# A transformer layer with 16 experts on one core: routed rows found set by set, and two weight chunks loaded earlier

## What was changed

- DVE chooses the latents, finds their places and their rows, and only then chooses the context's. Before, both choices came first, then the rows of context, then those of latents. The rows of each set have their own transposition on PE, their own copy and their own semaphore count, and the first expert's fetch of a set starts with that set's rows. Its rows are turned, scaled and multiplied set by set too: the first gate product runs over the sets outside and over the eight steps of depth inside.
- Two of the 16 slots lie in room that is free early (`early`), and are loaded once the second branch's first half and the last turned rows of the merge are through. The fourth gate chunk of the modulation is loaded with the other three, ahead of the last chunk of the out product. The store of `x_r` to `x1_dram` is split into column halves, the first one behind `out0`.
- Buffers move accordingly; the turned rows for the router (`x2_t`) are two tensors.
- PE's two middle groups of experts are written out. The other engines keep their loop.
- The first scatter waits for the whole store of x1; the last expert's product with its gate waits for the scatters, whose buffer it now overlaps.

The diff, cut to its core:

```diff
-        gate2 = at("gate2", 8192, [P, D])
+        gate2 = at("gate2", 61440, [P, D])
...
-                    at("raw_gate3", RING, [P, CH])]
+                    at("raw_gate3", 8192, [P, CH])]
...
-        extra = [at(f"extra{n}", o, [P, CH]) for n, o in enumerate((RING + 8192, RING + 16384, 122880, 131072, RING, 12288,
-                                                                    20480, 28672, 77824, 86016, 40960, 49152))]
+        early = [at(f"early{n}", o, [P, CH]) for n, o in enumerate((73728, 133120))]
+        late = [at(f"late{n}", o, [P, CH]) for n, o in enumerate((RING, RING + 8192, RING + 16384, 122880, 8192, 16384, 24576,
+                                                                 32768, 40960, 49152))]
...
         def expert_chunk(c):
             s = c % ESLOT
-            w = raw[:, (NCH + s) % NRAW, :] if s < NRAW else extra[s - NRAW]
+            w = early[s] if s < 2 else raw[:, (NCH + s - 2) % NRAW, :] if s < 2 + NRAW else late[s - 2 - NRAW]
...
                 if n == CHUNK["gemm", 14, 1]:
                     sp.wait_ge(s_half, gemm_half(11, 3) + 1)
-                    for q in range(3):
+                    for q in range(4):
                         gate_chunk(q)
...
-                    if first and c == 3:
-                        sp.wait_ge(s_half, DENSE_HALVES)
-                        gate_chunk(3)
-                    if first and c == 4:
+                    if first and c == 2:
+                        for t in range(NT):
+                            sp.wait_ge(s_x0, t + 1)
+                            sp.dma_start(x1_dram[t * P:(t + 1) * P, 0:NW], x_r[:, t, 0:NW]).then_inc(s_x1out, 16)
+                    if first and c == 9:
                         for t in range(NT):
                             sp.wait_ge(s_x1, t + 1)
-                            sp.dma_start(x1_dram[t * P:(t + 1) * P, :], x_r[:, t, :]).then_inc(s_x1out, 16)
+                            sp.dma_start(x1_dram[t * P:(t + 1) * P, NW:D], x_r[:, t, NW:D]).then_inc(s_x1out, 16)
                         sp.dma_start(x1_dram[TOK:TOK + CAPC, :], x_r[0:CAPC, 0, :]).then_inc(s_x1out, 16)
                     if not first or c >= ESLOT:
                         sp.wait_ge(s_half, i * GC + DENSE_HALVES + c - ESLOT + 1)
-                    elif c < NRAW:
-                        last_use = NCH - NRAW + c
+                    elif c == 0:
+                        sp.wait_ge(s_half, gemm_half(12, 1) + 1)
+                    elif c == 1:
+                        sp.wait_ge(s_mtr, 2 * NT)
+                    elif c < 2 + NRAW:
+                        last_use = NCH - NRAW + c - 2
                         sp.wait_ge(s_half, 2 * last_use + 2)
-                    elif c == 4:
+                    elif c == 6:
                         sp.wait_ge(s_half, DENSE_HALVES)
-                    elif c == 6:
+                    elif c == 9:
                         sp.wait_ge(s_lgt, 2)
-                    elif c == 8:
+                    elif c == 10:
                         sp.wait_ge(s_gmod, 4)
-                    elif c == 12:
-                        sp.wait_ge(s_x2out, 16 * (NT + 1))
                     elif c == 14:
                         sp.wait_ge(s_xf, NT)
-                        sp.wait_ge(s_x1out, 16 * (NT + 1))
+                        sp.wait_ge(s_x1out, X1_STORED)
...
-            keep_warm(24)
-            for n, v in enumerate((2, 0, 1)):
-                pe.wait_ge(s_rowf, n + 1)
-                mm = pe.transpose(bank(3, v * NE, (v + 1) * NE), rows_f[:, v, :, :].rearrange("e q b -> e (q b)"),
+            keep_warm(20)
+            for v in range(SETS):
+                pe.wait_ge(s_rowf, v + 1)
+                mm = pe.transpose(bank(3 - v if v < 2 else 4, 0, NE), rows_f[:, v, :, :].rearrange("e q b -> e (q b)"),
                                   ident[0:NE, 0:NE])
...
+                mm.then_inc(s_rowt, 1)
+                keep_warm((5, 10, 2)[v])
...
+                if first and (kind, e) == ("g", 0):
+                    for v in range(SETS):
+                        for k in range(KD):
+                            c = c0 + k // 2
+                            pe.wait_ge(s_slot[c % ESLOT], expert_raw(c, i))
+                            pe.wait_ge(s_xe0, v * KD + k + 1)
+                            mm = set_product(bank(v, 0, 256), xe[:, 0, v], expert_chunk(c)[:, k % 2, :], spread_columns, k)
+                            if v == SETS - 1 and k % 2 == 1:
+                                mm.then_inc(s_half, 1)
+                    return
...
-            groups(pe, body)
+            for i in range(NG):
+                body(i, i == 0, i == NG - 1)
...
-            scaled(0, 0, None)
+            for v in range(SETS):
+                act.wait_ge(s_xt0, v + 1)
+                for k in range(KD):
+                    act.activation(xe[:, 0, v, k, :], xt[:, v, k, :], ACT.Identity, scale=scale2[:, k, v // 2:v // 2 + 1],
+                                   bias=mod_t[:, 24 + k, v // 2:v // 2 + 1]).then_inc(s_xe0, 1)
             groups(act, body)
...
+            lat, con = slice(0, LAT), slice(LAT, TOK)
+            dve.wait_ge(s_quarter, 1)
+            choose(lat, 0, CAPL // 8)
+            positions(lat)
+            for r in range(4):
+                find(0, r, lat)
+            rows_found(0, 32, 0)
+            find(1, 0, lat)
+            rows_of(0)
+            for r in range(1, 4):
+                find(1, r, lat)
+            rows_found(1, 32, 0)
+            choose(con, 8, 1)
+            rows_of(1)
+            choose(con, 9, 1)
+            positions(con)
+            for r in range(2):
+                find(2, r, con)
+            rows_found(2, CAPC, LAT)
+            first_turn(0)
+            rows_of(2)
+            first_turn(1)
...
+            first_turn(2)
+            dve.tensor_copy(gates[:, 0, :].unsqueeze(2), xg[:, 0, :, 256:257]).then_inc(s_xgt, 1)
...
                 for v in range(SETS):
+                    if n == 0:
+                        pool.wait_ge(s_rows, v + 1)
                     pool.indirect_dma_start(xg[:, n % 2, v, :], None, x2_quarters[:, :],
-                                            bass.IndirectOffsetOnAxis(ap=rows[:, v, n:n + 1], axis=0)).then_inc(s_xgd[n % 2], 16)
+                                            bass.IndirectOffsetOnAxis(ap=rows[:, v, n:n + 1], axis=0))\
+                        .then_inc(s_xgd[n % 2] if n else s_xg0[v], 16)
...
-            pool.wait_ge(s_rows, 1)
             pool.wait_ge(s_x2out, 16 * (NT + 1))
             fetch(0)
```

More of the change, by code:

```diff
@@ L121 @@
 GC = 12 * EG
+X1_STORED = 16 * (2 * NT + 1)
 QROW = 256 + NE
@@ L337, in build @@
         out_tmp = at("out_tmp", 61440, [P, 2, NW])
[L339 to L353, removed]
+        xn_p = at("xn_p", 81920, [P, NT, 4, QROW])
+        x2_t = [at("x2_t0", 122880, [P, 4, TOK]), at("x2_t1", 103680, [P, 4, TOK])]
+        squares2 = at("squares2", 117760, [P, D])
+        aff_t = at("aff_t", 103680, [NE, TOK])
+        left = at("left", 106240, [NE, TOK])
+        count = at("count", 108800, [NE, TOK])
+        chosen = at("chosen", 111360, [NE, TOK])
+        pos_t = at("pos_t", 113920, [NE, TOK])
+        ones16 = at("ones16", 116480, [NE, LAT])
+        soft = at("soft", 118528, [P, NT, NE])
+        top8 = at("top8", 118848, [NE, 10, 8])
+        soft_s = at("soft_s", 119168, [P, 3, NT])
+        ids_u = at("ids_u", 119232, [NE, SETS, 32], U32)
+        ids_f = at("ids_f", 119616, [NE, SETS, 32])
+        rows_f = at("rows_f", 120000, [NE, SETS, 4, 32])
         quarter = at("quarter", 147456, [NE, 4, 32])
@@ L363, in build @@
         ss_half = at("ss_half", 73024, [P, 2, NT])
[L364 to L368, removed]
-        extra = [at(f"extra{n}", o, [P, CH]) for n, o in enumerate((RING + 8192, RING + 16384, 122880, 131072, RING, 12288,
-                                                                    20480, 28672, 77824, 86016, 40960, 49152))]
-        h_t = at("h_t", 94208, [P, SETS, 256])
-        ht2 = at("ht2", 97280, [P, SETS, KD, 32])
+        squares_h = at("squares_h", 141312, [P, NW])
+        xg = at("xg", 65536, [P, 2, SETS, QROW])
+        xt = at("xt", 81920, [P, SETS, KD, 32])
+        xe = at("xe", 84992, [P, 2, SETS, KD, 32])
+        early = [at(f"early{n}", o, [P, CH]) for n, o in enumerate((73728, 133120))]
+        late = [at(f"late{n}", o, [P, CH]) for n, o in enumerate((RING, RING + 8192, RING + 16384, 122880, 8192, 16384, 24576,
+                                                                 32768, 40960, 49152))]
+        h_t = at("h_t", 91136, [P, SETS, 256])
+        ht2 = at("ht2", 94208, [P, SETS, KD, 32])
         gate2_q = at("gate2_q", 0, [P, 2, 256])
         y_q = at("y_q", 2048, [P, 2, SETS, 256])
-        bias_q = at("bias_q", 57344, [P, 256])
-        y_z = at("y_z", 65536, [P, D])
-        x_f = at("x_f", 100352, [P, NT, D])
+        bias_q = at("bias_q", 61440, [P, 256])
+        y_z = at("y_z", 2048, [P, D])
+        x_f = at("x_f", 97280, [P, NT, D])
```

(98 more changed lines are left out.)

## The program it belongs to

```python
def expert_choice_ffn(h, w_router, w_gate, w_up, w_down):
    b, n, d = h.shape
    cap = CAPACITY_FACTOR * n // N_EXPERTS          # 2 * n // 16
    aff = jax.nn.softmax(jnp.einsum('bnd,de->bne', h, w_router).astype(jnp.float32), axis=-1)
    gates, idx = lax.top_k(jnp.swapaxes(aff, 1, 2), cap)
    xe = jax.vmap(lambda hb, ib: hb[ib])(h, idx)
    a = jnp.einsum('becd,edf->becf', xe, w_gate)
    u = jnp.einsum('becd,edf->becf', xe, w_up)
    ye = jnp.einsum('becf,efd->becd', jax.nn.silu(a) * u, w_down) * gates[..., None].astype(h.dtype)
    return jax.vmap(lambda yb, ib: jnp.zeros((n, d), yb.dtype).at[ib.reshape(-1)].add(yb.reshape(-1, d)))(ye, idx)

x = x + gate1 * m                                   # m: output of the attention half
h = rms_norm(x, g_ffn) * (1.0 + scale2) + shift2
x = x + gate2 * expert_choice_ffn(h, *moe_w)
```

## Baseline

| | before |
|---|---|
| median of 3 runs | 1179.27 us (1178.81 to 1180.54) |
| the profiled execution's own time | 1180.34 us |
| its span, first to last instruction | 1178.5 us |
| PE busy | 1105.9 us, 94% |
| PEld, DVE, ACT, POOL busy | 823.8, 448.8, 365.0, 200.2 us |
| moved by DMA | 303.49 MB, mean 258 GB/s |
| queue of the sync engine (q1) | 273.21 MB, 61.2% of 16 engines' span |
| mean granted TensorE clock | 0.979 of full speed |

### Its profile

The page is one execution under the profiler, slowest core; times in us unless marked ns, Lnnn a source line. Parts: engine busy times, 40 slices in busy tenths (PEclk is TensorE's granted clock), DMA queues, the critical chain, the costliest instruction groups (busy, mean ns, idle before and its releaser), DMA issues.

```text
span 1178.5 us, 28128 instructions
## 1 busy us (share of the span) xinstructions
PE 1105.9 (94%) x12405; PEld 823.8 (70%) x12405; DVE 448.8 (38%) x751; ACT 365.0 (31%) x810; POOL 200.2 (17%) x237
## 2 busy tenths in 40 slices
PE   6999999999999999999977999999989999999993
PEld 4679877778876777777845777777758888655541
DVE  4574458889956143245272011111111111101113
ACT  4333337777743212112232122222212221022103
POOL 2343350000000000010014022222222222121210
PEclk9999999999999999999998999999989999999997
DMA  9942242111052434556199999999999999999995
GB/s 364 313 189 72 72 99 50 23 40 29 30 199 94 152 113 142 179 184 249 56 394 415 387 391 397 395 395 397 395 397 401 399 401 403 395 397 386 377 328 200
DMA packets 116298, 303.49 MB, mean 258 GB/s; under 512 B 27737, under 2 KB 34738, under 8 KB 115666
## 3 DMA queue, kind: packets, MB, share of 16 engines
q1 hardware_dynamic: 103536, 273.21, 61.2%
q0 software_dynamic: 11472, 20.99, 6.7%
q10 hardware_dynamic: 1170, 7.48, 1.5%
HBM read 276.78 MB, written 19.64 MB: 252 GB/s over the span
## 4 chain that ended last, share of the span: by engine, by line
PE 73%; DMA 11%; DVE 7%; SPq 3%; issue 3%; ACT 2%; POOL 0%; ACTq 0%; DVEq 0%; POOLq 0%
PE ps L1190 33%; PE ps L760 9%; PE ps L762 9%; PE ps L761 9%; DMA extra<-in_w_exp_down_dram 5%; PE ps L986 2%; DMA raw<-in_w_exp_down_dram 2%; SPq L705 2%; PE ps L970 2%; DVE neg_max L1791 2%; PE ps L1009 1%; DMA raw_first<-in_w_in_dram 1%; PE ps L1005 1%; DVE q_lo_t L1783 1%; DMA raw<-in_w_in_dram 1%
## 5 line engine op out<-in xcount | busy, mean ns | idle before, releaser
L1190 PE MATMUL ps<-extra,xe 128*32 128x256 f32 x4416 | 244.4, 381 | 5.9 <-issue 5.2
L1190 PEld LDWEIGHTS ps<-extra,xe 128*32 128x32 f32 x4416 | 174.6, 111 | 72.4 <-issue 7.7
L1548 ACT ACTIVATE xe<-xt,mod_t,scale 128x64 f32<-128x64 f32 (+1 forms) x256 | 83.2, 413 | 207.7 <-DVE gates L2054 207.7
L2292 POOL DMA_INDIRECT x_dram<-y_q,rows x45 | 71.4, 1587 | 377.2 <-DVE y_q L2074 368.1
L2074 DVE SCALAR_TENSOR_TENSOR y_q<-ps,gates,gate_q 128x256 f32<-128x256 f32 x45 | 19.0, 478 | 301.9 <-PE ps L1190 301.9
L1190 PE MATMUL ps<-extra,ht 128*32 128x256 f32 x2304 | 128.5, 380 | 3.4 <-DMA extra<-in_w_exp_down_dram 3.4
L760 PE MATMUL ps<-w_hi,ht 128*128 128x512 f32 (+1 forms) x320 | 124.7, 390 | 0.0
L762 PE MATMUL ps<-w_hi,ht 128*128 128x512 f32 (+1 forms) x320 | 121.7, 380 | 0.0
L761 PE MATMUL ps<-raw_lo,ht 128*128 128x512 f32 (+1 forms) x320 | 121.7, 380 | 0.0
L1190 PEld LDWEIGHTS ps<-extra,ht 128*32 128x32 f32 x2304 | 90.0, 110 | 39.7 <-DMA extra<-in_w_exp_down_dram 6.8
L1190 PE MATMUL ps<-raw,xe 128*32 128x256 f32 x1728 | 98.8, 388 | 7.3 <-ACT xe L1548 4.9
(11 more groups left out here) (301 smaller groups left out, 1558.2 us busy)
## 6 DMA issues: line engine op xcount, KB each, us to landing
extra<-in_w_exp_down_dram SPq DMA_DIRECT2D x52, 1024.0 KB, 21.0
extra<-in_w_exp_up_dram SPq DMA_DIRECT2D x48, 1024.0 KB, 19.8
extra<-in_w_exp_gate_dram SPq DMA_DIRECT2D x44, 1024.0 KB, 19.7
raw<-in_w_exp_gate_dram SPq DMA_DIRECT2D x20, 1024.0 KB, 18.3
raw<-in_w_in_dram SPq DMA_DIRECT2D x16, 1024.0 KB, 5.7
raw<-in_w_exp_up_dram SPq DMA_DIRECT2D x16, 1024.0 KB, 18.8
raw<-in_w_mod_dram SPq DMA_DIRECT2D x12, 1024.0 KB, 7.1
raw<-in_w_exp_down_dram SPq DMA_DIRECT2D x12, 1024.0 KB, 21.7
```

Of the source, the lines that this page charges most:

```text
L1190: mm = pe.matmul(out[32 * q:32 * q + 32, :], x[:, k, :], columns_of(w, q), start=(k == 0), stop=(k == KD - 1))
L1548: a = act.activation(xe[:, e % 2, sets, k, :], xt[:, sets, k, :], ACT.Identity, scale=scale2[:, k, v:v + 1], bias=mod_t[:, 24 + k, v:v + 1])
L2292: pool.indirect_dma_start(x1_quarters[:, :], bass.IndirectOffsetOnAxis(ap=rows[:, v, n:n + 1], axis=0), y_q[:, n % 2, v, :], None, compute ...
```

## Expected

The expert weight stream bounds the kernel from about 590 to 1127 us. A gain of 8.3 us, taken between 6 and 11, with unrolling's 1 us offset by 1 us for longer code, gave 1171 us, range 1165 to 1175.5.

## Measured

The kernel now needs 0.53% less time.

| | before | after |
|---|---|---|
| median (6 runs each) | 1180.08 us (1178.81 to 1182.6) | 1174.32 us (1171.11 to 1175.39) |
| ratio, 95% interval | | 0.9947 [0.9935, 0.9959] |
| profiled execution: its time, its span | 1180.34, 1178.5 us | 1175.39, 1173.6 us |
| PE busy | 1105.9 us | 1104.6 us |
| q1, instruction queue (q8) | 273.21, 1.64 MB | 273.21, 1.61 MB |

It moves the same bytes and PE does the same work. The chain of waits after (start us, us, what) has no stop at 874 us any more, and from 891 us it alternates between weight chunks and PE; before, that began at 1002 us. The last chunk lands at 1122.3 us (before 1127.3).

What follows compares the result with a forecast made beforehand.

Steps and rivals of the forecast that it cites:

- The stream of expert weights bounds the kernel: From about 590 to 1127 us the weight stream, at 399 GB/s with queues full, was taken to bound the kernel.
- 4.4 MB leave the stretch in which the stream is busy: Two weight chunks, fourth gate chunk and half the x1 store move into the out product: 11 us at 399 GB/s.
- Between 6 us (PE's lead) and 11 us (the bytes), take 8.3: Gain of the whole change, chosen between PE's earlier start and the traffic moved out: 8.3 us.
- PE's first block ends at 644.1 us before and at 638 us after: PE's first expert product: 192 instructions at 54 ns end it at 644.1 us before; after, PE is 6 us ahead.
- The table of rows lands at 620 to 621 us: Before the first expert: first rows known at 617 us, but the waiting queue goes on only at 620 to 621.
- The context set arrives at 634 us: Last set of the first expert's rows: arrives at 634 us, its third of the product, 3.5 us, ends at 638.
- Unrolling is worth 1 us: PE's expert groups: unrolling removes the 5.16 us stop at 873.89 us, counted as 1 us because the stream ends last.
- a longer instruction stream costs 1 us: PE's unrolled expert code: 1 us taken off the gain for its longer instruction stream.
- The strongest way to slower: Unrolled PE code, loaded through full queues, stops PE several us at more places: 1184 us; chance of slower 0.04.

## Looking back

### Why the prediction was right

The cause: PE's first gate block (the first expert's product with its gate weights) ended 6.3 us earlier, at 639.7 in place of 646.0 us, because two sets of rows were multiplied while the third was still being fetched; the third set arrived at 631.6 us in both kernels. So PE gave weight slots free earlier. The first slot was loaded again 1.1 us earlier (637.1 in place of 638.3 us), and the thirteenth reload, for which the stream of before had run dry, came 6.3 us earlier (668.2 in place of 674.5 us). The weight stream ends last. By 590 us it had moved 4.5 MB more than before, it lost 3.1 MB of that again while it stood still with full slots, and at 700 us it was 2.4 MB ahead, 5.9 us at 398 GB/s; measured were 5.8 us by the medians, and 4.9 us between the two executions from which these rows are read. With the overlap alone taken out, by letting the first product wait for all three sets, the stream was 4.5 MB ahead at 590 us as well, but then lost 5.5 MB; the kernel took 1182.6 us, 8.3 us more, and the whole gain was gone.

By the windows both halves were needed. Before, the stream moved 396 to 419 GB/s from 590 to 660 us, so an earlier PE by itself could only have filled its one pause between 660 and 700 us, 0.8 MB or 2 us; the rest needed bytes that had gone out earlier. This is an estimate from the windows of the two traces, not a run.

- *The stream of expert weights bounds the kernel, and the gain is no more than PE's earlier start allows.* Right. From 700 to 1100 us every 100 us move 394 to 401 GB/s in both kernels. After, 16 slots are full, the queue waits 21.6 us for a slot, and from 631 to 637 us it moves nothing. In none of the five kernels run, the changed one and four variants of it, was the gain larger than the lead of PE's first gate block: with the table of rows stored first the block ended 9.9 us earlier than before, and the kernel was 7.6 us faster.
- *4.4 MB leave the stretch in which the stream is busy, 11 us of the stream.* The bytes were right (4.5 MB by the windows), their worth was not. With the two weight chunks put back behind the out product, 2.1 MB or 5.3 us at the stream's rate, the kernel took 1174.4 us, as with them early. The stream only stood still for a shorter time.
- *Between 6 us (PE's lead) and 11 us (the bytes), take 8.3.* This is the term that was mis-sized. The lead bounds the gain, as the prediction itself had said; the middle between a bound and a looser bound has no mechanism behind it. PE's lead measured 6.3 us and the gain 5.8, just below the lower end; it lies in the forecast because the range of the time reached further, down to a gain of some 4 us.
- *PE's first block ends at 644.1 us before and at 638 us after, a lead of 6 us.* The lead was right (6.3 us), in part by luck, since both ends were 1.7 to 1.9 us too early (646.0 and 639.7 us). The working took 54 ns for each of the 192 instructions, which is PE's later pace: before, they took 12.25 us and not 10.4, and the granted clock was 0.53 from 633.7 to 637 us.
- *The table of rows lands at 620 to 621 us and holds the first fetch.* Right: it landed at 620.4, and the fetch went out at 620.7, 4 us after its rows were known. With weight chunks held back until the table was stored, the first fetch left at 616.9 us, PE began 3.3 us earlier and the kernel took 1172.3 us.
- *The context set arrives at 634 us and its third of the product ends at 638.* The set arrived at 631.6 us, 4.5 us after its fetch was begun, while DMA fell from 321 to 149 GB/s. With DMA at 417 GB/s the same fetch took 6.8 us (the two weight chunks put back behind the out product) and 7.5 us (the table stored first). But PE was busy with the other two sets until 636: its first 64 instructions took 5.1 us, and 3.5 us at full clock, and the third set had to queue behind them. PE, not the fetch, set the end.
- *Unrolling is worth 1 us, as the stream ends last; a longer instruction stream costs 1 us.* The net of nothing is near what was found, but neither term was measured alone. With PE's loop back, PE stopped for 4.87 us again and the kernel took 1175.5 us, 1.2 us more, with overlapping intervals. The instruction queue moved 1.61 MB with the groups written out and 1.64 MB with the loop, so the longer code did not load more. The stop at the loop's branch fits what the Trainium skill says under "Instruction fetch mechanics" of the page "Runtime: NRT & Kernel Launch": a taken branch whose target is not in the fetched window has to wait for its instructions.
- *The strongest way to slower, stops all over PE's written-out code.* Did not happen: the waits of PE after 600 us have no row that ends in its own issue.

What stays open: the other 2.4 MB that went out early, the half store of x1 and the fourth gate chunk, were not put back, neither alone nor with the two weight chunks. Alone they would fit into the 3.1 MB that the stream lost while it stood still; all 4.5 MB together would not, and some 1.4 MB, 3.5 us, should then be missing. Both are estimates from the windows. What the new order of the choice and the search of rows is worth by itself, without the product set by set, was not tested either.

### What to carry to other kernels

A ring of buffers that is full caps what an early load can bring: once all slots are issued and landed, the stream waits for the first release, and further early bytes gain nothing unless a slot comes free earlier. The two belong together: early bytes give the stream a lead, and the consumer's start says how much of it is kept (here 2.4 of 4.5 MB). So read, at the handover, when the queue issued its last slot and when it issued the next, and if there is a gap, work on the consumer's first releases (its first operand, the order in which it finishes with slots), even at the price of holding some loads back. Where two bounds cap the same gain, take the smaller one, not their middle.

### What the runs showed of the hardware

PE's clock at the first expert went with what PE had done just before. In the changed kernel its last products ahead of the wait ended near 625 us, the first product began at 627.4 us, and the granted clock was 0.70 from 627 to 630 us. With the table of rows stored first the first product began at 624.2 us, directly behind such work, and the clock was 1.00 (2.4 GHz). The first 32 instructions took 2.95 us with the wait and 1.93 us without it. With the two early weight chunks put back behind the out product PE waited 2.2 us, the clock was 0.50 (1.2 GHz) from 627 to 630 us, and they took 3.54 us. In all five executions in which PE had waited 2.1 to 9.5 us ahead of its first product, the kernel before among them, it began below full clock. Timeline and window of the changed kernel, then the window with the table first, then timeline and window with the two chunks put back:

```profile
627.41 2.95 PE L1196 MATMUL ps<-early,xe 128*32 128x256 f32 x32 [2.12 <-ACT xe L1583]
```

```profile
627.00:630.00 3.00, 2.59 (x32) 1.74 (x36) 0.54 (x3) 3.00 (x11) 2.24 (x3) 0.70 0.83 321
```

```profile
624.00:627.50 3.50, 3.39 (x65) 2.50 (x68) 0.54 (x3) 3.50 (x13) 2.73 (x3) 1.00 1.03 419
```

```profile
626.87 3.54 PE L1196 MATMUL ps<-early,xe 128*32 128x256 f32 x32 [2.17 <-ACT xe L1583]
```

```profile
627.00:630.00 3.00, 3.00 (x32) 1.62 (x34) 0.54 (x3) 3.00 (x12) 2.39 (x3) 0.50 1.02 419
```

The pieces of a store of 2.9 MB on ACT's queue (the table of rows) took up to 15.2 us to land beside a full weight queue, and up to 9.8 us where six weight chunks were held back until it was through. This agrees with the Trainium skill, page "DMA: Bandwidth & Descriptors", section "Queues, rings and completion order", by which each DMA engine takes turns between the queues that have work for it.
